# The last level of a gated recurrence as elementwise products summed by one matmul with ones

## The diff under test

At the last level (m = 1) every query of an odd position meets exactly the key before it. GpSimd now takes one difference of 512 elements (later minus earlier) instead of two, ScalarE exponentiates 512 elements instead of 1024. VectorE multiplies the 512 later queries by the decay, waits for that, and multiplies the result by the 512 earlier keys. TensorE sums the products over the 128 features with one fp32 product of a 128 x 128 matrix of ones and the 512 columns, in the same bank of PSUM; every row of the result holds all sums, and the masked copy (L1507, unchanged) picks the entries. The other levels are as before.

```diff
@@ differences(eng, L)
             b, d = halves(flat(bT), m), halves(d, m)
+            if m == 1:
+                return eng.tensor_tensor(dec[:, L % 2, 0:NW], b[:, :, 1, 0], b[:, :, 0, 0], ALU.subtract)
             end = b[:, :, 0, m - 1:m].broadcast_to([P, HPG * P // m, m])
@@ ScalarE, recur
-                    dif = tiles(dec[:, L % 2])[:, :, 0, :] if L == len(LEVELS) else dec[:, L % 2]
+                    dif = (tiles(dec[:, L % 2])[:, :, 0, :] if L == len(LEVELS) else
+                           dec[:, L % 2, 0:NW] if LEVELS[L] == 1 else dec[:, L % 2])
                     nc.scalar.activation(dif, dif, ACT.Exp).then_inc(sig("decays"), 1)
@@ TensorE, recur
-                    for i in range(2 * HPG):
+                    if m == 1:
+                        last = nc.tensor.matmul(PS[:, XA + L % 4, :], ones, zT[:, L % 2, NW:2 * NW], start=True, stop=True)
+                    for i in range(2 * HPG if m > 1 else 0):
                         last = nc.tensor.matmul(PS[:, XA + L % 4, i * 64:(i + 1) * 64], z[:, i],
                                                 zt[:, i, :, 1, :], start=True, stop=True)
                     last.then_inc(sig(f"level{L}_scored"), 1)
@@ VectorE, decay(L)
                         dve.wait_ge(sig(f"level{L - 2}_scored"), g + 1)
+                    if L == len(LEVELS) - 1:
+                        later, products = zT[:, L % 2, 0:NW], zT[:, L % 2, NW:2 * NW]
+                        nc.vector.tensor_tensor(later, halves(flat(qT), 1)[:, :, 1, 0], dec[:, L % 2, 0:NW], ALU.mult)\
+                          .then_inc(sig("q_stepped"), 1)
+                        dve.wait_ge(sig("q_stepped"), g + 1)
+                        nc.vector.tensor_tensor(products, halves(flat(kT), 1)[:, :, 0, 0], later, ALU.mult)\
+                          .then_inc(sig("decayed"), 1)
+                        return
```

## What the kernel has to compute

```python
def step(state, inp):
    qc, kc, vc, gc = inp
    b = jnp.cumsum(gc, axis=2)
    ...
    diff = b[:, :, :, None, :] - b[:, :, None, :, :]
    decay = jnp.exp(jnp.where(tri, diff, -jnp.inf))
    scores = jnp.einsum('bhtsk,bhsk->bhts', qc[:, :, :, None, :] * decay, kc)
    o_intra = jnp.einsum('bhts,bhsv->bhtv', scores, vc)
```

## Baseline

| | |
|---|---|
| time, median of 3 runs (lowest to highest) | 1912.54 us (1912.38 to 1912.82) |
| the profiled execution: its time, its span | 1911.41 us, 1909.6 us |
| mean granted TensorE clock | 0.992 |
| TensorE matmul busy | 1829.0 us, 96% |
| TensorE weight load busy | 1534.5 us, 80% |
| VectorE busy | 1295.6 us, 68% |
| ScalarE busy | 891.2 us, 47% |
| GpSimd busy | 107.5 us, 6% |
| products of the seven levels (L974), all four groups | 448 records |
| their `zT` products on VectorE (L1493, L1494) | 64, median 0.683 us each |
| differences on GpSimd (L196, L197) | 56 |

### One profiled run, no edit

One profiled execution on the slowest core, in us unless ns is written; L12 is line 12 of the kernel. 1 busy time (PEld: TensorE's weight loads), 2 busy tenths in 40 slices (PEclk: granted clock), 3 DMA queues, 4 the chain that ended last, 5 costly groups with the idle time before them and its releaser, 6 DMA issues.

```text
span 1909.6 us, 24440 instructions
## 1 busy us (share of the span) xinstructions
PE 1829.0 (96%) x8884; PEld 1534.5 (80%) x8884; DVE 1295.6 (68%) x1361; ACT 891.2 (47%) x1007; POOL 107.5 (6%) x76
## 2 busy tenths in 40 slices
PE   1999999999999999999999997999999999999997
PEld 1777888888888888887878886888888888888886
DVE  5898767676676676667767645566666666665557
ACT  4544455654644644653433445434434443443443
POOL 0000000130130130130000001000000000000000
PEclk9999999999999999999999998999999999999999
DMA  9997557655755655646887653666666666665553
GB/s 380 366 346 258 189 176 254 238 181 190 240 176 195 233 176 199 210 164 217 278 287 263 220 190 109 232 229 211 221 226 224 208 233 226 218 216 174 196 188 132
DMA packets 115985, 423.38 MB, mean 222 GB/s; under 512 B 13008, under 2 KB 13392, under 8 KB 115408
## 3 DMA queue, kind: packets, MB, share of 16 engines
q1 hardware_dynamic: 115920, 422.51, 64.8%
HBM read 420.36 MB, written 2.10 MB: 221 GB/s over the span
## 4 chain that ended last, share of the span: by engine, by line
PE 56%; issue 30%; DVE 5%; POOL 5%; DMA 2%; ACT 1%; SPq 0%; POOLq 0%; DVEq 0%; ACTq 0%
PE PS L832 18%; PE PS L833 18%; PE PS L834 18%; DVE ada_acc L1220 3%; POOL dec L196 3%; POOL dec L197 2%; DMA ada_raw<-in_ada 1%; DVE wlo L1213 1%; DMA zT<-in_ada 1%; PE PS L850 1%; PE PS L841 1%; PE PS L1131 0%; DMA raw<-in_w_start 0%; PE PS L867 0%; PE PS L892 0%
## 5 line engine op out<-in xcount | busy, mean ns | idle before, releaser
L1213 DVE TENSOR_TENSOR wlo<-raw,whi 128x1024 fp32r<-128x1024 f32 x600 | 731.8, 1222 | 421.1 <-ACT whi L462 420.9
L462 ACT ACTIVATE whi<-raw 128x1024 fp32r<-128x1024 f32 x600 | 629.6, 1053 | 739.5 <-PE PS L834 663.8
L832 PE MATMUL PS<-whi,hT_hi 128*128 128x512 f32 x1792 | 709.0, 396 | 17.2 <-DVE wlo L1213 9.1
L834 PE MATMUL PS<-whi,hT_lo 128*128 128x512 f32 x1792 | 699.2, 390 | 0.0
L833 PE MATMUL PS<-wlo,hT_hi 128*128 128x512 f32 x1792 | 699.0, 390 | 0.0
L832 PEld LDWEIGHTS PS<-whi,hT_hi 128*128 128x128 f32 x1792 | 337.3, 188 | 89.9 <-issue 8.8
L834 PEld LDWEIGHTS PS<-whi,hT_lo 128*128 128x128 f32 x1792 | 337.2, 188 | 71.5
L833 PEld LDWEIGHTS PS<-wlo,hT_hi 128*128 128x128 f32 x1792 | 337.7, 188 | 67.3 <-issue 0.2
L832 PE MATMUL PS<-whi,cT_hi 128*128 128x512 f32 (+1 forms) x592 | 230.3, 389 | 4.9 <-DVE wlo L1213 3.4
L834 PE MATMUL PS<-whi,cT_lo 128*128 128x512 f32 (+1 forms) x592 | 227.2, 384 | 0.0
L833 PE MATMUL PS<-wlo,cT_hi 128*128 128x512 f32 (+1 forms) x592 | 227.2, 384 | 0.0
(11 more groups left out here) (213 smaller groups left out, 1065.4 us busy)
## 6 DMA issues: line engine op xcount, KB each, us to landing
ada_raw<-in_ada SPq DMA_DIRECT2D x142, 512.0 KB, 4.8
raw<-in_w_gate SPq DMA_DIRECT2D x88, 512.0 KB, 4.2
raw<-in_w_up SPq DMA_DIRECT2D x88, 512.0 KB, 4.2
raw<-in_w_down SPq DMA_DIRECT2D x88, 512.0 KB, 3.8
raw<-in_w_start SPq DMA_DIRECT2D x80, 512.0 KB, 4.6
raw<-in_w_hf SPq DMA_DIRECT2D x32, 512.0 KB, 4.0
raw<-in_w_hq SPq DMA_DIRECT2D x32, 512.0 KB, 5.2
raw<-in_w_hi SPq DMA_DIRECT2D x32, 512.0 KB, 4.1
```

The lines of the kernel that those rows point to most:

```text
L462: nc.scalar.activation(whi[:, pl.slot(c), 0:w], raw[:, pl.slot(c), 0:w], ACT.Copy)\
L832: nc.tensor.matmul(o, hi[:, kt, tok], whi[:, s, cols], start=start, stop=False)
L834: last = nc.tensor.matmul(o, lo[:, kt, tok], whi[:, s, cols], start=False, stop=stop)
L1213: nc.vector.tensor_tensor(wlo[:, s, 0:w], raw[:, s, 0:w], whi[:, s, 0:w].bitcast(F32), ALU.subtract)\
```

## Forecast, written ahead of the run

The prediction took TensorE, busy for 96% of the span, to bound the kernel. From 1912.5 us it took off 3.7 us for four shorter last levels and added 0.2 us, giving 1909.0 us, with a range of 1907.6 to 1911.0 us.

## On the chip

Change in run time: -0.21%.

| | before | after |
|---|---|---|
| median time of 15 runs (lowest to highest) | 1912.61 us (1910.74 to 1915.04) | 1908.32 us (1906.42 to 1910.83) |
| ratio to before, 95% interval | | 0.9979 (0.9971 to 0.9987) |
| span of the profiled execution | 1909.6 us | 1906.1 us |
| granted TensorE clock | 0.992 | 0.991 |

The change makes the kernel faster by 4.0 us by the ratio, with an interval of 2.5 to 5.5 us; the medians differ by 4.3 us and the two profiled spans by 3.5 us.

The account below looks back on a forecast made before the run.

Parts of the forecast that it names:

- TensorE bounds, with no slack there: Around the last level, TensorE is busy for 96% of the span; whatever it does less comes off the end directly.
- The price of the new product: Last level of a head group: one fp32 product of 512 columns costs 0.86 us, replacing eight products costing 1.79 us.
- Up to 0.1 us given back in each looped group: VectorE's dependent products at the last level may make TensorE wait up to 0.1 us per looped group, 0.3 us at most.
- The wait of the following cross step stays at 0.17 us: In the step after the last level, the wait of 0.17 us is counted from VectorE's earlier end and stays.
- the 0.93 us forecast for a group: Each of the four head groups saves about 0.93 us at its last level, together 3.7 us.
- GpSimd's and ScalarE's halved work is off the path: At the last level, GpSimd's halved differences and ScalarE's halved exponentials are off the path; no size was given.
- The sum: Whole kernel: 1912.5 - 3.7 + 0.2 = 1909.0 us.
- The two terms: Whole kernel: 3.7 us saved on the last levels of four groups, and 0.2 us added back in the sum.
- the 0.18% forecast: Whole kernel: a gain of 0.18%, just short of the 0.2% bound; chance of faster by over 0.2% was 0.42.

## Review

### Why the prediction was right, and where a step missed

The main cause: TensorE sets the end around the change, and the last level's place in its queue shrank from 1.79 to 0.87 us in each of the three looped head groups and by 0.89 us in the fourth, 3.7 us in all; a longer cross step took some of it back, and the four groups together gained 3.4 us in the trace. With TensorE's part of the change alone the kernel took 1907.9 us against 1912.2 us; with the other engines' part alone it took 1911.4 us, whose ratio interval (0.9986 to 1.0004) holds no change.

- **TensorE bounds, with no slack there.** Right. Eight more of the products with ones in each group, 32 in all, added 27.7 us, 0.87 us each, which is the whole of their price.
- **The price of the new product: 0.86 us, read from four like it elsewhere in the trace.** Right: 0.87 us in the changed kernel. What made the reading good was counting to the second projection behind the product and taking off one pitch of 0.23 us. Counted only to the first projection behind them, the four products seem to cost 0.76 us each and a set of eight small ones 1.70 us; nine products with ones in a row showed 0.86 us each, and five sets of eight 1.79 us a set. The Trainium skill, "FP8 and Floating Point Precision", TensorE Precision Notes, says that true fp32 takes four passes through the array. The trace agrees: one fp32 product of 512 columns costs 0.86 to 0.87 us, an fp32r product of the same shape 0.23 us, so 3.7 to 3.8 times as much.
- **Up to 0.1 us given back in each looped group, because VectorE's two products now depend on each other.** The size was near by luck, the step's cause was wrong. The second product does start 0.11 us later (0.71 instead of 0.60 us behind the first), but it still ends in time for TensorE's product to start one pitch behind the projection before it: with the dependent products and the old eight products of TensorE a loop turn took 142.40 us, as before (142.38 us).
- **The wait of the following cross step stays at 0.17 us.** Wrong by 0.07 us, and here the give-back lies. The prediction counted the wait from the end of VectorE's chain (the masked copy and the products of the cross step) and let TensorE come to it unchanged. From the start of the level's first product to the weight load of the cross step, which needs that chain, 4.47 us passed before and 3.61 us after, 0.86 us less; to TensorE's last projection before the cross step it was 4.33 and 3.40 us, 0.93 us less. TensorE comes 0.07 us earlier than the chain, so the weight load waits 0.24 us, and the cross step costs 0.07 us more (1.44 instead of 1.37 us from the projection before it to the second behind it). With TensorE's part alone, where VectorE's products are independent, it waits 0.25 us; with the other engines' part alone 0.18 us. So the longer wait belongs to the product with ones. It makes up most of what lies between the 0.93 us forecast for a group and the 0.83 us measured over a loop turn; the last 0.03 us are not accounted for. In the fourth group the cross step costs the same before and after.
- **GpSimd's and ScalarE's halved work is off the path.** Right. The chain that ended last holds GpSimd with 5% of the span before and after, so this had to be tried: with one of 15 differences taken away in each group and half of an exponential, but TensorE's eight products left, a loop turn took 142.40 us, against 142.38 us before.
- **The sum: 1912.5 less 3.7 plus 0.2, 1909.0 us; measured 1908.3 us.** The two terms held in size: 3.7 us saved on the last level, and about 0.2 us given back, three times the 0.07 us of the cross step and not by the dependent products. The trace shows 3.4 us for the four groups. The medians differ by 4.3 us; the interval of the ratio (2.5 to 5.5 us) holds both, and where the 0.9 us between them comes from isn't settled. The measured gain, 0.21% with an interval of 0.13 to 0.29%, and the 0.18% forecast can't be told apart.

### What to carry to other kernels

Where TensorE is busy all the time, as here, price a small insertion by the distance to the second regular product behind it, less one pitch, and take the price of a new shape from a like product elsewhere in the same trace: read so, 0.86 us was foretold and 0.87 us measured. Small products are not priced by their columns alone: here eight of 64 columns, each with its own weights, cost twice what one of 512 columns costs (1.79 against 0.87 us), and the elementwise work that makes this possible was free on engines with idle time. When TensorE gets shorter at one place, look at the next step that needs a result of the other engines: here their chain moved up by 0.86 us and TensorE by 0.93 us, and the difference came back as a wait.

### What the runs showed of the hardware

A loop body that grew by 32 fp32 products on TensorE (five sets of eight instead of one) lost 1.46 and 1.75 us at its two loop turns on "issue", and the instruction queue moved 1.00 MB in 61 packets instead of 0.69 MB in 42. From the third group to the fourth, which stands behind the loop, there was no such gap. Eight more products with 512 columns in the body brought no gap either (42 packets). That the gaps come from the body's length was not tried by itself.

The Trainium skill, "Runtime: NRT & Kernel Launch", Instruction fetch mechanics, says that instructions are kept in a small memory for each engine and that a taken branch to a page that isn't held there forces a fetch; the packets (61 instead of 42) and the gaps of the run with five sets agree with that.

One idle gap here cost more than its length. After the second of these gaps, in which TensorE stood idle for 1.75 us behind products of a single column, the granted clock went to 0.50 (1.2 GHz) for about 3 us, and that cost another 1.6 us: projections started 0.43 us apart instead of 0.23. After the first gap, 1.46 us, it stayed at 1.00.

The projection behind an fp32 product of 512 columns starts early and lasts 0.80 us instead of 0.39. The distance to it, 0.46 us, is therefore 0.4 us short of the product's price, 0.87 us.
